# Ending unit 2 and the samples before unit 3's output stage, with unit 3's last gates in 320 and 192 tokens

**Profiler page.** One profiled execution on the slowest core, in us unless ns is written; L12 is line 12 of the kernel. 1 busy time (PEld: TensorE's weight loads), 2 busy tenths in 40 slices (PEclk: granted clock), 3 DMA queues, 4 the chain that ended last, 5 costly groups with the idle time before them and its releaser, 6 DMA issues.

```text
span 688.3 us, 14523 instructions; the slowest of 8 cores (685.3 to 688.3 us)
## 1 busy us (share of the span) xinstructions
PE 654.4 (95%) x4062; PEld 318.3 (46%) x4062; DVE 466.1 (68%) x868; ACT 334.8 (49%) x588; POOL 49.6 (7%) x97
## 2 busy tenths in 40 slices
PE   1999999999999999999999999899999999999992
PEld 0344444444444444444455555446544555455440
DVE  3884557975578674587575547996568768845676
ACT  2623326564663334758623234476575433244673
POOL 0110010100000101101000001000001001000000
PEclk9999999999999999999999999999999999999997
DMA  8899788725171458945979979992506257371006
GB/s 199 177 201 192 134 167 146 114 49 93 33 123 31 74 81 191 158 142 92 236 138 215 163 136 153 267 150 55 94 7 114 68 117 129 66 124 32 1 32 248
DMA packets 44219, 85.05 MB, mean 124 GB/s; under 512 B 6112, under 2 KB 29152, under 8 KB 42720
## 3 DMA queue, kind: packets, MB, share of 16 engines
q0 software_dynamic: 13392, 45.85, 41.0%
q1 hardware_dynamic: 29312, 29.15, 17.3%
q10 hardware_dynamic: 1440, 9.12, 3.9%
HBM read 107.56 MB, written 11.86 MB: 173 GB/s over the span
## 4 chain that ended last, share of the span: by engine, by line
PE 81%; DVE 5%; DMA 5%; issue 4%; ACT 2%; SPq 1%; DVEq 1%; ACTq 0%
PE bank L587 24%; PE bank L709 17%; PE bank L718 17%; PE bank L734 8%; PE bank L724 4%; DMA h<-xp 3%; PE bank L595 3%; DMA Z<-glu_s 2%; PE bank L757 2%; PE bank L697 2%; PE bank L651 2%; PE bank L744 1%; SPq L1256 1%; DVE rows L951 1%; PE bank L620 1%
## 5 line engine op out<-in xcount | busy, mean ns | idle before, releaser
L587 PE MATMUL bank<-rows,wring 128*128 128x512 bf16 (+1 forms) x1224 | 235.2, 347 | 2.1 <-DVE dt L1060 1.6
L587 PEld LDWEIGHTS bank<-rows,wring 128*128 128x128 bf16 x1224 | 108.2, 98 | 118.3 <-issue 7.1
L718 PE MATMUL bank<-rows,wring 128*128 128x512 bf16 (+1 forms) x640 | 130.5, 347 | 0.0
L709 PE MATMUL bank<-rows,wring 128*128 128x512 bf16 (+1 forms) x640 | 121.1, 347 | 1.2 <-DVE cx_s L1043 1.2
L718 PEld LDWEIGHTS bank<-rows,wring 128*128 128x128 bf16 x640 | 58.4, 98 | 62.7
L1220 POOL DMA_DIRECT2D wring<-wts x82 | 43.6, 534 | 572.5 <-PE bank L587 220.3
L709 PEld LDWEIGHTS bank<-rows,wring 128*128 128x128 bf16 x640 | 56.6, 98 | 58.7 <-issue 2.2
L788 ACT ACTIVATE stat<-h 128x512 bf16<-128x512 f32 (+1 forms) x104 | 56.3, 552 | 49.7 <-DVE h L1117 37.8
L1105 DVE TENSOR_TENSOR h<-bank,h 128x512 f32<-128x512 f32 (+1 forms) x80 | 47.7, 609 | 44.3 <-PE bank L709 42.7
L1111 DVE SCALAR_TENSOR_TENSOR at<-at,bank 128x512 f32<-128x512 f32 (+1 forms) x80 | 48.4, 606 | 27.8 <-ACT at L880 26.0
L875 ACT ACTIVATE rows<-h 128x512 bf16<-128x512 f32 (+1 forms) x80 | 43.5, 561 | 44.9 <-DVE h L1105 43.5
(11 more groups left out here) (109 smaller groups left out, 618.6 us busy)
## 6 DMA issues: line engine op xcount, KB each, us to landing
wring<-wts POOLq DMA_DIRECT2D x82, 512.0 KB, 7.7
Z<-glu SPq DMA_DIRECT2D x128, 67.0 KB, 7.0
h<-xp SPq DMA_DIRECT2D x8, 512.0 KB, 17.7
wide<-xp ACTq DMA_DIRECT2D x2, 2048.0 KB, 10.7
y_p<-h ACTq DMA_DIRECT2D x4, 1024.0 KB, 12.9
h<-xp SPq DMA_DIRECT2D x2, 2048.0 KB, 17.2
y_p<-h SPq DMA_DIRECT2D x3, 1024.0 KB, 4.0
Z<-glu_s SPq DMA_DIRECT2D x32, 75.2 KB, 6.9
```

The costliest lines, as they stand in the source:

```text
L587: mm = pe.matmul(b[:, 0:T(t)], lhsT=wt(t, chunk, k), rhs=src[:, k, 0:T(t)], start=(k == 0), stop=(k == 7))
L709: mm = pe.matmul(b[:, 0:T(t)], lhsT=wt(t, chunk, k), rhs=yc(t)[:, k, 0:T(t)], start=(k == 0), stop=(k == 7))
L718: mm = pe.matmul(b[:, 0:T(t)], lhsT=wt(t, (f"gate{l}", oc), k), rhs=hb(t)[:, k, 0:T(t)], start=(k == 0), stop=(k == 7))
```

**Old kernel.**

- time, median of 3 runs: 690.12 us
- time of the profiled execution: 689.86 us
- its span on the slowest core: 688.3 us
- spans of the eight cores: 685.3 to 688.3 us
- PE (TensorE matmul) busy: 654.4 us, 95%
- DVE (VectorE) busy: 466.1 us, 68%
- ACT (ScalarE) busy: 334.8 us, 49%
- granted TensorE clock, by core: 0.992 to 0.994
- weight pieces loaded: 82, of 512 KB as bf16

**Computes.**

```python
def _trunk(x, p, ...):
    h = x
    for i in range(DEPTH):                      # DEPTH = 2, D_MODEL = 1024
        hn = _rmsnorm(h, norm_g[i])
        if i % 2 == 0:                          # mixers A and B: gated convolutions
            proj = einsum('btd,de->bte', hn, w_in_even[j])
            ...
            out = einsum('bte,ed->btd', concatenate([y_a, y_b], -1), w_out_even[j])
        else:                                   # mixer C: causal pooling
            proj = einsum('btd,de->bte', hn, w_in_odd[j])
            ...
            out = einsum('btc,cd->btd', y_c * silu(z), w_out_odd[j])
        h = h + out
        pe = einsum('btk,kd->btd', p[i], ple_proj[i])
        h = h + pe * sigmoid(einsum('btd,de->bte', h, ple_gate[i]))
    y = _rmsnorm(h, final_norm_g)
```

**Change tried.**

`ending` takes the place of the last `between`, `gates` and final norm. It runs the output stages of unit 2 and S, then their gates, then unit 3's output stage with the norms of unit 2 and S beside it, and then unit 3's gates: all eight chunks for the tokens 0 to 319, and again for the tokens 320 to 511, each with its own norm and stores. Chunk 0 and chunk 1 of the first part are one interleaved step. The norm sums of the first part come after two chunks of the second. The nine pieces of `out1`, `gate1` and `ple1` are loaded a second time for unit 3.

```diff
+OUTS = 4
+CUT = 320
...
+AGAIN = 9
+def where(t, chunk):
+    i, n = WHERE[chunk]
+    return (i + AGAIN if t == 3 and i >= NP - AGAIN else i), n
...
-        else:
-            between(p, a, b, 1)
-        gates(p, a, b, 1)
-    total(p, 3, 2, summed(3, 2))
-    p.put("ACT", p.now - 8, "logexp")
-    root(p, ((3, 2),), 14, 3, False, False)
-    p.put("SP", p.now + 40, "tails")
-    for part in (0, 2, 3):
-        p.put("SP", p.now + 60 + 12 * part, "store", 3, part)
+            gates(p, a, b, 1)
+    ending(p)
...
+def ending(p):
+    staggered(p, eight("out", 2, 1), [eight("out", S, 1)], OUTS)
+    staggered(p, eight("gate", 2, 1), [eight("gate", S, 1)], 2)
+    both = [lambda: total(p, 2, 2, summed(2, 2)), lambda: total(p, S, 2, summed(S, 2)), lambda: root(p, ((2, 2), (S, 2)), 1, 6)]
+    staggered(p, eight("out", 3, 1), [[]], 8, {2: both})
+    p.put("ACT", p.now + 10, "store", S, 0)
+    p.put("SP", p.now + 16, "store", 2, 0)
+    p.put("SP", p.now + 24, "store", 2, 1)
+    p.put("SP", p.now + 30, "tails")
+    for s in range(2):
+        f = (CUT if s == 0 else 512 - CUT) / 512
+        for k in range(8):
+            if s and k == 2:
+                sums(p, 0)
+            if s or k:
+                p.put("PE", p.now, "part_gate" if s or k > 1 else "part_pair", k, s)
+            p.now += 10 * f
+            p.put("ACT", p.now + (6 if s == 0 and k == 0 else 1), "part_tg", k, s)
+            p.put("DVE", p.now + 2 + 2 * f, "part_gp", k, s)
+            p.put("DVE", p.now + 2 + 6 * f, "part_hend", k, s)
+            p.put("ACT", p.now + 2 + 10 * f, "part_square", k, s)
+    p.put("ACT", p.now + 1.5, "logexp")
+    sums(p, 1)
+def sums(p, s):
+    f = (CUT if s == 0 else 512 - CUT) / 512
+    for k in range(8):
+        p.put("PE", p.now, "part_sum", k, s)
+        p.now += f
+    p.put("ACT", p.now + 14 * s, "part_root", s)
+    for k in range(8):
+        p.put("DVE", p.now + 8 + 14 * s + (4.5 if s == 0 else 1) * k, "part_scale", k, s)
+    for half in range(2 + s):
+        p.put("SP", p.now + 40 + half + 14 * s, "part_store", half, s)
...
+        def part_pair(k, s):
+            n, (a, b_) = width(s), edges(s)
+            into = [take(("part_gate", m, s), ("part_tg", (m, s))) for m in range(2)]
+            use(pe, 3, ("gate1", k), ("part_gate", (k, s)))
+            for i in range(8):
+                pe.wait_ge(*past("hb", (3, 1, i)))
+                for m in range(2):
+                    mm = pe.matmul(into[m][:, 0:n], lhsT=wt(3, ("gate1", m), i), rhs=hb(3)[:, i, a:b_], start=(i == 0), stop=(i == 7))
...
+            for m in range(2):
+                part_ple(m, s)
...
+        def part_root(s):
+            if s == 0:
+                logexp()
+            i, before = roots.take(("part", s), ("part_hn", (7, s)))
...
+            act.wait_ge(*past("part_psum", (7, s)))
...
+            if s == 0:
+                act.preload_act_table_set(PLAIN)
...
         def weights(n):
-            p, i = divmod(n, NP)
+            p, i = piece_of(n)
             if n >= NSLOT:
-                pool.wait_ge(*past(*c.last_use(divmod(n - NSLOT, NP))) if c.seen else (c.sem("proj"), 1))
+                pool.wait_ge(*past(*c.last_use(piece_of(n - NSLOT))) if c.seen else (c.sem("proj"), 1))
...
-            pool.dma_start(out=wring[n % NSLOT][:], in_=wts[i]).then_inc(*up(f"w{n % NSLOT}", (p, i), 16))
+            pool.dma_start(out=wring[n % NSLOT][:], in_=wts[i if i < NP else i - AGAIN]).then_inc(*up(f"w{n % NSLOT}", (p, i), 16))
...
+        def part_store(half, s):
+            a, b = edges(s)
+            k0, k1 = (((0, 4), (4, 8)), ((0, 4), (4, 7), (7, 8)))[s][half]
+            sp.wait_ge(*past("part_hn", (k1 - 1, s)))
+            sp.dma_start(out=y_p[3].rearrange("p (k t) -> p k t", t=512)[:, k0:k1, a:b], in_=h[1][:, k0:k1, a:b]).then_inc(*up("yst1", 3, 16))
```

More of the change, by code:

```diff
@@ L475, in hb, with width, edges @@
         return hn(t)
+    def width(s):
+        return CUT if s == 0 else 512 - CUT
+    def edges(s):
+        return (0, CUT) if s == 0 else (CUT, 512)
     def bare(t):
@@ L544, in wt @@
     def wt(t, chunk, k):
-        i, n = WHERE[chunk]
-        w = 2 if len(PIECES[i]) == 8 else 8
+        i, n = where(t, chunk)
+        w = 2 if chunk[0] in ("map", "ple0", "ple1") else 8
         return piece(t, i)[:, (n * w + k) * 128:(n * w + k + 1) * 128]
     def use(e, t, chunk, key):
-        i, _ = WHERE[chunk]
+        i, _ = where(t, chunk)
         e.wait_ge(*past(f"w{(ph(t) * NP + i) % NSLOT}", (ph(t), i)))
@@ L710, in out, with part_gate, part_ple, part_sum @@
             mm.then_inc(*up("pout", (t, l, oc)))
+        def part_pair(k, s):
[6 more added lines that the diff above has]
+                    mm = pe.matmul(into[m][:, 0:n], lhsT=wt(3, ("gate1", m), i), rhs=hb(3)[:, i, a:b_], start=(i == 0), stop=(i == 7))
+                    if i == 7:
+                        mm.then_inc(*up("part_gate", (m, s)))
+            for m in range(2):
+                part_ple(m, s)
+        def part_gate(k, s):
+            n, (a, b_) = width(s), edges(s)
+            use(pe, 3, ("gate1", k), ("part_gate", (k, s)))
+            b = take(("part_gate", k, s), ("part_tg", (k, s)))
+            for i in range(8):
+                mm = pe.matmul(b[:, 0:n], lhsT=wt(3, ("gate1", k), i), rhs=hb(3)[:, i, a:b_], start=(i == 0), stop=(i == 7))
+            mm.then_inc(*up("part_gate", (k, s)))
+            part_ple(k, s)
+        def part_ple(k, s):
+            n, (a, b_) = width(s), edges(s)
+            use(pe, 3, ("ple1", k), ("part_ple", (k, s)))
+            b = take(("part_ple", k, s), ("part_gp", (k, s)))
+            pe.wait_ge(*past("pin1", (3, 1)))
+            for i in range(2):
+                mm = pe.matmul(b[:, 0:n], lhsT=wt(3, ("ple1", k), i), rhs=pT[1][:, i, a:b_], start=(i == 0), stop=(i == 1))
+            mm.then_inc(*up("part_ple", (k, s)))
+        def part_sum(k, s):
+            if k == 0:
+                take_sum(("part_ss", s), ("part_ln", s))
+            pe.wait_ge(*past("part_sq", (k, s)))
+            a, b_ = edges(s)
+            pe.matmul(sbank(("part_ss", s))[:, 0:width(s)], lhsT=onesb[:], rhs=stat[1][:, k, a:b_],
+                      start=(k == 0), stop=(k == 7)).then_inc(*up("part_psum", (k, s)))
         def gate(t, l, oc):
@@ L758, in map_ @@
                 mm.then_inc(*up("pmap", (t, m)))
-        stages = {"opening": opening, "v": v, "g": g, "z": z, "conv": conv, "cg": cg, "ax": ax, "bg": bg, "az": az, "lnsum": lnsum, "sum": sum_, "part": part, "whole": whole,
+        stages = {"opening": opening, "v": v, "g": g, "z": z, "conv": conv, "cg": cg, "ax": ax, "bg": bg, "az": az, "lnsum": lnsum, "sum": sum_, "part_gate": part_gate, "part_pair": part_pair, "part_sum": part_sum, "part": part, "whole": whole,
                   "out": out, "gate": gate, "pair": pair, "u": u, "zz": zz, "map": map_}
@@ L880, in tg, with part_tg, part_square @@
             act.activation(out=x[:, 0:T(t)], in_=bank(("gate", t, l, oc))[:, 0:T(t)], func=AF.Tanh, scale=0.5).then_inc(*up("tg", (t, l, oc)))
+        def part_tg(k, s):
+            x = take(("part_tg", k, s), ("part_hend", (k, s)))
+            act.wait_ge(*past("part_gate", (k, s)))
+            act.activation(out=x[:, 0:width(s)], in_=bank(("part_gate", k, s))[:, 0:width(s)], func=AF.Tanh, scale=0.5).then_inc(*up("part_tg", (k, s)))
+        def part_square(k, s):
+            a, b = edges(s)
+            act.wait_ge(*past("pmap", (3, 7)))
+            act.wait_ge(*past("part_hend", (k, s)))
+            act.activation(out=stat[1][:, k, a:b], in_=h[1][:, k, a:b], func=AF.Square).then_inc(*up("part_sq", (k, s)))
+        def part_root(s):
+            if s == 0:
+                logexp()
+            i, before = roots.take(("part", s), ("part_hn", (7, s)))
+            if before is not None:
+                act.wait_ge(*past(*before))
+            act.wait_ge(*past("part_psum", (7, s)))
+            r = rt[i][:, 0:width(s)]
+            act.activation(out=r, in_=sbank(("part_ss", s))[:, 0:width(s)], func=AF.Ln, bias=EPS, scale=1.0 / 1024.0).then_inc(*up("part_ln", s))
+            act.wait_ge(*past("part_ln", s))
+            act.activation(out=r, in_=r, func=AF.Exp, scale=-0.5).then_inc(*up("part_root", s))
+            if s == 0:
+                act.preload_act_table_set(PLAIN)
         def ue(t, m):
@@ L917, in twice @@
             act.activation(out=glu_s[:, j, :], in_=glu_s[:, j, :], func=AF.Copy, scale=2.0).then_inc(*up("twice", j))
-        stages = {"square": square, "high": high, "logexp": logexp, "early": early, "store": store, "twice": twice, "root": root, "th": th, "szb": szb, "sqb": sqb, "cgs": cgs, "a0": a0, "sza": sza, "m2": m2,
+        stages = {"part_tg": part_tg, "part_square": part_square, "part_root": part_root, "square": square, "high": high, "logexp": logexp, "early": early, "store": store, "twice": twice, "root": root, "th": th, "szb": szb, "sqb": sqb, "cgs": cgs, "a0": a0, "sza": sza, "m2": m2,
```

(34 more changed lines are left out.)

**Forecast.** TensorE was taken to bound the last 90 us until a final 15 us chain of single steps. Minus 4.8 and plus 3.4 us or less, about 3 us gained at the middle, gave 687.0 us, between 684.3 and 690.4.

**After the run.** The edit hardly moved the run time (+0.35%).

The change makes the kernel slower by a third of a per cent: 692.95 us against 690.2 us on the same chip, ratio 1.0035 with a 95% interval of 1.0026 to 1.0044. The two times are medians of eight executions, and the ratio leaves out the one of each eight that fell in a slow state and took over 790 us. The prediction was 687.0 us.

A forecast was written before the change was run, and what follows sets the result against it.

The forecast's parts named there:

- a chain of single steps: After the last gate: tanh, two VectorE gate steps, table load, square, root, eight scalings and last store at 512 tokens, 15 us.
- the scalings: In the final chain: eight scalings at 192 instead of 512 tokens fall from 5.39 to about 2.9 us, minus 2.5.
- six other steps: In the final chain: tanh, product, addition, square, logarithm and exponential save 0.3 us each, minus 1.8 us.
- the store: At the end of the final chain: the last store, 4.0 us, may save 0.5 us.
- the sums of the first 320 tokens: Ahead of the last gates: eight norm sums, most of which had stood behind them, cost about 1.1 us.
- 1.8 for ScalarE: In the last six narrow gates: tanh, square, two table loads and root take 7.7 us against TensorE's 5.9, plus 1.8.
- lost overlap: Where unit 2's and unit 3's stages no longer overlap: stalls, plus 0.5 us.
- nine more weight pieces: Reloads for unit 3: they find idle DMA engines; one lands in 8.1 us, unit 3's output stage gives nearly 14.
- The rival: Last four pieces land serially, TensorE waits some 5 us for the embedding's piece: 692 us; slower by over 0.2%: 0.13.

**Why the prediction was wrong.**

**What bounds the kernel.** Said was that TensorE sets the last 90 us and a chain of single steps the last 15 us. That held for the kernel before. It stopped holding for the changed one, where VectorE took 1.26 us for each of the last gates against TensorE's 0.83 us, and this the prediction did not carry through.

**The gain in the final chain.** Said were 2.5 us from the scalings, 1.8 us from six other steps and 0.5 us from the store, 4.8 us. From the last addition to the end the kernel took 12.8 us before and 7.7 us after: 5.1 us. The mechanism was right, but that the two sums agree is in part luck. Three of the six steps, tanh, product and addition, stand ahead of that point, so the prediction's own terms for this chain are 3.9 us. Up to the first scaling the kernel saved 0.9 us, as said for square, logarithm and exponential; the scalings fell from 5.39 to 2.73 us, 2.7 us; and from the last scaling to the end it took 3.0 us for 4.5 us, where 0.5 us had been charged: 1.5 us. The 0.9 us for tanh, product and addition did not come. From the last product on TensorE to the last addition it took 2.3 us before and 3.6 us after, and 2.0 us where the first part's norm was left out.

**What stands ahead of that chain.** Charged were 3.4 us: 1.1 for the sums of the first 320 tokens, 1.8 for ScalarE, 0.5 for lost overlap. The last addition came 7.5 us later, and this is where the prediction failed, in two terms.

- *"Stalls where unit 2's and unit 3's stages no longer overlap: plus 0.5."* With the split undone, and the new order and reloads kept, the last addition came 2.2 us later than before (77.1 against 74.8 us), and the stretch from unit 2's first output matmul to the end took 2.3 us more. Ending unit 2 and S first puts their sixteen scalings on VectorE beside unit 3's output stage; additions wait behind them, and unit 3's first gate, which formerly stood behind unit 2's gates, now follows at once and waits for the last of them. With whole gates, spreading those scalings out took back 1.3 us, and unit 3's first gate with its product took 2.8 us for 4.1 us; with the split kept it took back nothing, and waits came up later, while VectorE was never idle for longer than 0.18 us. The other 1.0 us is read from the trace and was not tested. The term was sized without a row for VectorE's order at that point.
- *"7.7 us against TensorE's 5.9 us: plus 1.8."* The first part's norm within the last gates moved the last addition by 4.3 us: with its root and scalings left out that came at 78.0 us of the stretch instead of 82.3 us, and the stretch fell from 90.0 to 86.1 us. The sum of ScalarE's busy time was about right, but a difference of busy sums assumes that the other engines use the time. They did not. The root holds every tanh for 3.9 us, three gates of 192 tokens in six banks are only 2.5 us, TensorE stops for 1.98 us and VectorE for 3.78 us. Then VectorE needs 1.26 us a gate, with a scaling of the first part in each, against TensorE's 0.83 us, and never catches up. VectorE's work in these gates was not priced at all. The two table loads alone, taken away with plain copies in place of logarithm and exponential, were worth 2.7 of the 4.3 us; 1.6 us stayed with the root's two activations and the scalings.

The remaining 0.9 us of the 7.5 us is the difference of the two kernels without a norm in the gates, 78.0 us with narrow gates against 77.1 us with whole ones. The sums of the first part, 1.1 us on TensorE, stand in it, which fits the term; they were not run by themselves.

**The main cause**, then: the final chain gained 5.1 us, and the last addition came 7.5 us later. Of this 4.3 us are the first part's norm within the last gates of 192 tokens, shown by leaving it out: that kernel took 0.998 of the kernel before, where the changed one took 1.0035. Another 2.2 us are the new order of the units, shown with whole gates, and 1.3 of them are the scalings of unit 2 and S beside unit 3's output stage. With the split alone undone the kernel still took 1.0034 of the kernel before. Each share was measured in a kernel of its own, and they don't add up strictly, as the spreading of the scalings shows.

**The reloads.** The prediction said that nine more weight pieces find idle DMA engines. No wait of TensorE in the last 130 us is for a piece, so the trace bears it out; the pieces landed in 9.4 us against 8.1 us, still in time. The reloads were not run by themselves, since unit 3 can't follow so far behind unit 2 without them. The rival, 692 us because of a wait of 5 us for a piece, came near the measured 692.95 us for a reason that did not occur.

**What to carry to other kernels.**

Work that is moved ahead of the last chain to shorten it must fit on every engine where it lands, in the order of that engine: compare its longest unbroken block with what the buffers hold there, and the busy time per tile of each engine, not the sums. Both get worse when the same move makes the tiles narrow, as the buffers then hold less time and fixed costs per instruction weigh more. Two table loads within gates of 512 tokens were free here; within gates of 192 tokens they cost 2.7 us.

**What the runs showed of the hardware.**

VectorE's f32 steps with two tensor inputs take 0.293, 0.357, 0.492 and 0.691 us for 128, 192, 320 and 512 elements, a straight line with about 0.16 us fixed. Matmuls of 192 columns followed each other at 0.08 us though each has a weight load of 0.098 us beside it, so narrow tiles lost nothing on TensorE itself. The stretch from unit 2's first output matmul to the end agreed within 0.5 us over the eight cores of each kernel, while their whole spans differed by up to 5 us.
